# More weight slots, earlier splits and ScalarE affine factors in the first projection stage of a hybrid attention and RWKV-7 layer

### Which function is being tuned?

```python
h = rms_norm(x, pre_mix_g)
proj = h @ w_in                       # q | k | v | shifted z (rr, kr, vr, wd, ad, gd) | gates
z = z + (z_prev - z) * rwkv_shift
y_attn = sink_window_attention(q, k, v, attn_sinks, rel_bias)   # 16 query heads, 2 key heads
w_log = -softplus(-(w0 + tanh(wd) @ w_decay_up)) - 0.5
decay = exp(-exp(w_log))
a = sigmoid(a0 + ad @ w_aaa_up)
kk = heads(k * k_k); kk = kk / max(norm(kk), 1e-12)
k = k * (1 + (a - 1) * k_a)
# per step: S = S*w + (S @ -kk) x (kk*a) + v x k;  y = S @ r
merged = g0 * (y_attn @ w_branch[0]) + g1 * (y_rwkv @ w_branch[1])
x = x + rms_norm(merged @ w_out, post_mix_g)
x = x + rms_norm(relu(rms_norm(x, pre_ffn_g) @ w_ff_up)**2 @ w_ff_down, post_ffn_g)
```

### Which lines change?

Four `raw` slots and three slots of `whi` and `wlo` take the place of two each, the copy of slab n waits for the low part of slab n - 3, and slabs 0 to 3 are split before block 0. TensorE runs slab 2 right after slab 1, and after it the small product for the relative bias, which ran before slab 0; its copy out to memory (`beta_d`) is issued by ScalarE in block 0. The product of the own keys moves from behind block 7 to behind block 4, and the ring of query panels, which now shares space with `kvw`, is loaded from block 6. The factors of `bk` are made by two ScalarE operations (`ka`, `kb`); VectorE then multiplies twice by `k * exp(-cum)`. The low-rank products and the score matmuls go in an order in which four quadrants of 64x64 follow each other. The gain `pre_mix` is applied once with the scaling, and one square of x moves to VectorE. The diff, cut to its core (renamed semaphores of later stages are left out):

```diff
-    raw = at_kib("raw", [2, KC, P], 10)
-    whi = at_kib("whi", [2, KC, P], 18, F32R)
-    wlo = at_kib("wlo", [2, KC, P], 26, F32R)
+    raw = [at_kib(f"raw{i}", [KC, P], k) for i, k in enumerate((10, 14, 176, 180))]
+    whi = [at_kib(f"whi{i}", [KC, P], k, F32R) for i, k in enumerate((18, 22, 184))]
+    wlo = [at_kib(f"wlo{i}", [KC, P], k, F32R) for i, k in enumerate((26, 30, 188))]
...
-            after(sp, "w_lo", n - 1)
-            sp.dma_start(raw[:, n % 2], win_s[:, :, c0:c0 + P]).then_inc(S(f"w_raw{n % 2}"), 16)
+            after(sp, "w_lo", n - 3)
+            sp.dma_start(raw[n % 4][:], win_s[:, :, c0:c0 + P]).then_inc(S(f"w_raw{n % 4}"), 16)
...
-            if m == 1:
...
+            if m == 0:
+                sp.dma_start(oneh[0:32, :], onehot).then_inc(S("tab_in"), 16)
+                sp.dma_start(relb[0:32, :], rel_bias).then_inc(S("tab_in"), 16)
+                sp.dma_start(sinkT[:], sinks).then_inc(S("tab_in"), 16)
+            if m == 2:
...
-            if m == 3:
+            if m == 6:
+                sp.wait_ge(S("kv_mm"), 1)
...
-            pool.wait_ge(S("kp"), m + 1)
-            nc.gpsimd.tensor_copy(kpo[:, m, :], tmp["kp"][:, OWN:T]).then_inc(S("kpo"), 1)
+            pool.wait_ge(S("k_sh"), m + 1)
+            pool.wait_ge(S("ka"), m + 1)
+            TT(kpo[:, m, :], tmp["kS"][:, OWN:T], tmp["ka"][:, OWN:T], ALU.mult).then_inc(S("kpo"), 1)
...
-        pe.wait_ge(S("sqs"), KC - 1)
-        mm(bank(7), ones[:], sqs[:], start=True, stop=True).then_inc(S("rms0_mm"), 1)
-        pe.wait_ge(S("tab_in"), 48)
-        mm(bank(6)[0:16, 0:BETA], relb[0:32, :], oneh[0:32, :], start=True, stop=True).then_inc(S("rms0_mm"), 1)
+        for i in range(2):
+            pe.wait_ge(S("sqs"), (3, 7)[i])
+            r = mm(bank(7), ones[:], sqs[:, i, :], start=(i == 0), stop=(i == 1))
+        r.then_inc(S("rms0_mm"), 1)
...
+        pe.wait_ge(S("w_lo"), 3)
+        slab_mm(2, 3)
+        pe.wait_ge(S("tab_in"), 48)
+        mm(bank(6)[0:16, 0:BETA], relb[0:32, :], oneh[0:32, :], start=True, stop=True).then_inc(S("rms0_mm"), 1)
...
+        def own_keys():
+
+            pe.wait_ge(S("kvw_in"), 16 * 5)
+            pe.wait_ge(S("hown"), 1)
+            pe.wait_ge(S("beta_ev"), 1)
+            for g in range(2):
+                for kc in range(KC):
+                    mm(bank(6)[:, P * g:P * g + P], kvw[:, kc, P * g:P * g + P], hown[:, kc, :], start=(kc == 0),
+                       stop=(kc == KC - 1))
+            for kc in range(KC):
+                r = mm(bank(6)[:, 2 * P:3 * P], hown[:, kc, :], kvw[:, kc, 2 * P:], start=(kc == 0), stop=(kc == KC - 1))
+            r.then_inc(S("kv_mm"), 1)
...
-            mm(bank(1), wl[0:64, P * m:P * m + P], tl[0:64, :], start=True, stop=True).then_inc(S("w_mm"), 1)
             after(pe, "ta", m)
-            mm(bank(2), wl[64:128, P * m:P * m + P], tl[64:128, :], start=True, stop=True).then_inc(S("a_mm"), 1)
+            for i in range(2):
+                for e in range(2):
+                    o, rows = 64 * ((e + i) % 2), slice(64 * e, 64 * e + 64)
+                    r = mm(bank(1 + e)[o:o + 64, :], wl[rows, P * m + o:P * m + o + 64], tl[rows, :], start=True, stop=True)
+                    if i == 1:
+                        r.then_inc(S(("w_mm", "a_mm")[e]), 1)
...
+            if m == 4:
+                own_keys()
...
-            for oo in range(2):
-                for mm_ in range(4):
+            for mm_ in range(4):
+                for oo in range(2):
                     for e in range(2):
...
-            act.wait_ge(S(f"w_raw{n % 2}"), 16 * (n // 2 + 1))
-            after(act, "slab_mm", n - 1)
-            A(whi[:, n % 2], raw[:, n % 2], ACT.Copy).then_inc(S("w_hi"), 1)
+            act.wait_ge(S(f"w_raw{n % 4}"), 16 * (n // 4 + 1))
+            after(act, "slab_mm", n - 2)
+            A(whi[n % 3][:], raw[n % 4][:], ACT.Copy).then_inc(S("w_hi"), 1)
...
         act.wait_ge(S("par_in"), 16)
         for i in range(4):
             act.wait_ge(S(f"x_in{i}"), 16)
-            squares(2 * i, 2 * i + 2)
+            A(sqt[:, 2 * i, :], xs[:, 2 * i, :], ACT.Square).then_inc(S("sq0"), 1)
+            if i < 3:
+                A(sqt[:, 2 * i + 1, :], xs[:, 2 * i + 1, :], ACT.Square).then_inc(S("sq0"), 1)
...
-        x_hi(0, 2)
+        x_hi(0, 1)
         w_hi(1)
-        x_hi(2, KC)
-
+        x_hi(1, 5)
+        w_hi(2)
+        x_hi(5, KC)
+        w_hi(3)
...
         act.wait_ge(S("slab_mm"), 1)
         A(tl[:], bank(5), ACT.Copy, scale=par[:, OM_L:OM_L + 1]).then_inc(S("lora"), 1)
-        w_hi(2)
...
-            w_hi(3 + 2 * m)
...
                 k_scaled(0)
+                act.wait_ge(S("beta_ev"), 1)
+                act.dma_start(beta_t.ap(), beta[0:16, :].unsqueeze(1).to_broadcast([16, CH, BETA])).then_inc(S("beta_out"), 16)
             act.wait_ge(S("cum"), m + 1)
...
+            act.wait_ge(S("ta"), m + 1)
+            after(act, "kpo", m)
+            A(tmp["ka"][:], tmp["ta"][:], ACT.Identity, scale=col(H_KA, m), bias=col(OH_KA, m)).then_inc(S("ka"), 1)
+            A(tmp["kb"][:], tmp["ta"][:], ACT.Identity, scale=col(H_KK, m), bias=col(H_KK, m)).then_inc(S("kb"), 1)
             act.wait_ge(S("k_sh"), m + 1)
             after(act, "ss_mm", m // 4)
             if m == 0:
                 act.wait_ge(S("beta_out"), 16)
             A(sq[m % 4][:], tmp["kS"][:], ACT.Square, scale=col("k_k", m)).then_inc(S("sq"), 1)
+            w_hi(4 + 2 * m)
             act.wait_ge(S("slab_mm"), 2 * m + 3)
             A(vb[:, m, CH:], bank(3), ACT.Copy, scale=col(OM_V, m)).then_inc(S("v_sc"), 1)
-            w_hi(4 + 2 * m)
+            if m == 4:
+                act.wait_ge(S("kv_mm"), 1)
+                A(flat(kd), bank(6)[:, 0:2 * P], ACT.Copy).then_inc(S("kv_ev"), 1)
+                A(vtok[:], bank(6)[:, 2 * P:3 * P], ACT.Copy).then_inc(S("kv_ev"), 1)
+            w_hi(5 + 2 * m)
...
-            TT(xs[:, kc, :], xs[:, kc, :], rst0[:], M_).then_inc(S("x_sc"), 1)
+            STT(xs[:, kc, :], xs[:, kc, :], col("pre_mix", kc), rst0[:], M_, M_).then_inc(S("x_sc"), 1)
...
-            TT(wlo[:, n % 2], raw[:, n % 2], whi[:, n % 2].bitcast(F32), SUB).then_inc(S("w_lo"), 1)
-
-        for kc in range(1, KC):
-            add_square(kc)
+            after(dve, "slab_mm", n - 2)
+            TT(wlo[n % 3][:], raw[n % 4][:], whi[n % 3][:].bitcast(F32), SUB).then_inc(S("w_lo"), 1)
...
+        w_low(2)
         dve.wait_ge(S("lora"), 1)
         STT(tl[:, 1:T], bank(5)[:, 0:T - 1], par[:, MU_L:MU_L + 1], tl[:, 1:T], M_, A_).then_inc(S("lora"), 1)
-        w_low(2)
+        w_low(3)
+        dve.wait_ge(S("rms0_mm"), 2)
+        nc.vector.tensor_copy(beta[0:16, :], bank(6)[0:16, 0:BETA]).then_inc(S("beta_ev"), 1)
...
-            dve.wait_ge(S("ta"), m + 1)
-            after(dve, "kpo", m)
-            TS(t["kp"], t["ta"], col(H_KA, m), col(OH_KA, m), M_, A_).then_inc(S("ka"), 1)
             dve.wait_ge(S("k_sh"), m + 1)
-            STT(t["be"], t["ta"], 1.0, t["kS"], A_, M_).then_inc(S("aa"), 1)
-            dve.wait_ge(S("ka"), m + 1)
-            TT(t["kp"], t["kS"], t["kp"], M_).then_inc(S("kp"), 1)
-            dve.wait_ge(S("aa"), m + 1)
             dve.wait_ge(S("eWi"), m + 1)
+            TT(t["eWi"], t["kS"], t["eWi"], M_).then_inc(S("kE"), 1)
+            dve.wait_ge(S("eW1"), m + 1)
+            STT(chunks(atl[:, m, :]), chunks(t["kS"]), col(N_KK, m), eW1[:, :, 0:CH], M_, M_).then_inc(S("at_k"), 1)
+            dve.wait_ge(S("kE"), m + 1)
+            dve.wait_ge(S("kb"), m + 1)
             if m == 0:
                 dve.wait_ge(S("hown"), 1)
-            STT(bk[:, m, :, 0:CH], chunks(t["be"]), col(H_KK, m), chunks(t["eWi"]), M_, M_)
-            dve.wait_ge(S("kp"), m + 1)
-            TT(bk[:, m, :, CH:], chunks(t["kp"]), chunks(t["eWi"]), M_).then_inc(S("bk_k"), 1)
-            dve.wait_ge(S("eW1"), m + 1)
-            STT(chunks(atl[:, m, :]), chunks(t["kS"]), col(N_KK, m), eW1[:, :, 0:CH], M_, M_).then_inc(S("at_k"), 1)
-            if 3 + 2 * m < NSLAB:
-                w_low(3 + 2 * m)
+            TT(bk[:, m, :, 0:CH], chunks(t["eWi"]), chunks(t["kb"]), M_)
+            TT(bk[:, m, :, CH:], chunks(t["eWi"]), chunks(t["ka"]), M_).then_inc(S("bk_k"), 1)
+            if 4 + 2 * m < NSLAB:
+                w_low(4 + 2 * m)
             if m + 1 < KC:
                 decay(m + 1)
             dve.wait_ge(S("v_sc"), m + 1)
             STT(vb[:, m, CH + 1:], bank(3)[:, 0:T - 1], col("mu_v", m), vb[:, m, CH + 1:], M_, A_).then_inc(S("v_sh"), 1)
-            if 4 + 2 * m < NSLAB:
-                w_low(4 + 2 * m)
+            if 5 + 2 * m < NSLAB:
+                w_low(5 + 2 * m)
```

More of the change, by code:

```diff
@@ L110, in build @@
     tmp = {n: at_kib("t_" + n, [T], 136 + 2 * i) for i, n in enumerate(
-        ["kS", "tw", "cum", "", "eWi", "ta", "kp", "be"]) if n}
+        ["kS", "tw", "cum", "", "eWi", "ta", "ka", "kb"]) if n}
     sq = [at_kib(f"sq{j}", [T], k) for j, k in enumerate((152, 142, 198, 200))]
@@ L115, in build @@
```

(78 more changed lines are left out.)

### Where does the old version spend its time?

How to read it: one execution, slowest core, us unless ns; L and a number is a source line. 1 busy time by engine, 2 the same in 40 slices (tenths; PEclk the granted TensorE clock), 3 DMA queues, 4 the chain that set the end, 5 groups by cost and what they waited for, 6 DMA issues and landing times.

```text
span 501.6 us, 9949 instructions; the slowest of 8 cores (492.8 to 501.6 us)
## 1 busy us (share of the span) xinstructions
PE 429.7 (86%) x4374; PEld 291.0 (58%) x4374; DVE 234.2 (47%) x357; ACT 157.3 (31%) x260; POOL 55.5 (11%) x94
## 2 busy tenths in 40 slices
PE   0398999889999979739999989999987959999674
PEld 0175777667676643338778757899974433443221
DVE  3768667567847999966223212244423150100003
ACT  4636444634441200640320112266520120210001
POOL 8111112100100002650000000011200000000000
PEclk9999999989999989958999977799985988999998
DMA  8836475232007169911472332760039999999970
GB/s 199 183 65 133 129 194 159 58 85 84 0 8 207 23 165 255 271 53 44 129 211 98 103 112 86 223 221 2 3 86 308 308 320 300 312 315 322 313 281 24
DMA packets 61242, 80.19 MB, mean 160 GB/s; under 512 B 7632, under 2 KB 29552, under 8 KB 61200
## 3 DMA queue, kind: packets, MB, share of 16 engines
q1 hardware_dynamic: 58272, 77.31, 53.0%
q10 hardware_dynamic: 2928, 2.26, 2.4%
HBM read 78.22 MB, written 1.05 MB: 158 GB/s over the span
## 4 chain that ended last, share of the span: by engine, by line
PE 64%; DVE 18%; DMA 10%; ACT 4%; issue 3%; SPq 0%; DVEq 0%; ACTq 0%
PE PS L509 17%; PE PS L472 13%; PE PS L671 8%; DMA panel<-w_down 6%; PE PS L524 4%; PE PS L811 3%; PE PS L822 3%; DVE stmp L1314 2%; PE PS L631 2%; PE PS L758 2%; DVE Tt L1290 2%; DVE XX L1333 2%; DMA xs<-xT 2%; DMA raw<-w_in 2%; DVE XS L1317 2%
## 5 line engine op out<-in xcount | busy, mean ns | idle before, releaser
L472 PE MATMUL PS<-r1h,whi 128*128 128x512 f32 x136 | 56.1, 412 | 11.2 <-DVE r1l L1187 6.1
L472 PE MATMUL PS<-r1h,wlo 128*128 128x512 f32 x136 | 54.9, 404 | 0.0
L472 PE MATMUL PS<-r1l,whi 128*128 128x512 f32 x136 | 54.8, 403 | 0.0
L882 ACT ACTIVATE ytmp<-PS 128x512 f32<-128x512 f32 (+2 forms) x25 | 14.6, 584 | 126.9 <-PE PS L509 126.4
L509 PE MATMUL PS<-ring,hown 128*64 128x128 f32 (+3 forms) x252 | 48.3, 419 | 3.3 <-DMA ring<-w_in 3.3
L472 PEld LDWEIGHTS PS<-r1h,whi 128*128 128x128 f32 x136 | 26.7, 196 | 25.9 <-issue 19.6
L509 PE MATMUL PS<-panel,f 128*64 128x512 f32 x128 | 30.1, 601 | 10.0 <-DMA panel<-w_down 10.0
L509 PE MATMUL PS<-panel,hf 128*64 128x512 f32 x128 | 30.4, 621 | 1.7 <-issue 1.7
L524 PEld LDWEIGHTS PS<-fold,ytmp 128*128 128x128 f32 x176 | 23.5, 210 | 11.8 <-issue 9.7
L509 PEld LDWEIGHTS PS<-ring,hown 128*64 128x64 f32 (+1 forms) x252 | 17.6, 139 | 21.6 <-issue 16.0
L472 PEld LDWEIGHTS PS<-r1h,wlo 128*128 128x128 f32 x136 | 26.6, 196 | 5.9
(11 more groups left out here) (235 smaller groups left out, 753.7 us busy)
## 6 DMA issues: line engine op xcount, KB each, us to landing
ring<-w_in SPq DMA_DIRECT2D x32, 512.0 KB, 5.8
panel<-w_up SPq DMA_DIRECT2D x16, 1024.0 KB, 19.0
panel<-w_down SPq DMA_DIRECT2D x16, 1024.0 KB, 17.0
raw<-w_in SPq DMA_DIRECT2D x17, 512.0 KB, 5.2
ring<-w_br SPq DMA_DIRECT2D x8, 512.0 KB, 3.8
panel<-w_br SPq DMA_DIRECT2D x4, 1024.0 KB, 8.4
panel<-w_out SPq DMA_DIRECT2D x4, 1024.0 KB, 13.8
xs<-xT SPq DMA_DIRECT2D x4, 512.0 KB, 8.2
```

The source lines that it names most:

```text
L472: r = mm(bank(bank_), w[:, n % 2, kc, :], x[:, kc, :], start=(kc == 0 and k == 0), stop=(kc == KC - 1 and k == 2))
L882: A(ytmp[j % 2][0:k, 0:ncol], bank(6 + j % 2)[0:k, 0:ncol], ACT.Copy).then_inc(S("job_ev"), 1)
```

### How fast was the old version?

| what | value |
|---|---|
| time, median of 3 runs | 501.7 us (500.64 to 504.16) |
| the profiled execution's own span, slowest core | 501.6 us (all cores 492.8 to 501.6) |
| TensorE busy | 429.7 us, 86% |
| VectorE busy | 234.2 us, 47% |
| ScalarE busy | 157.3 us, 31% |
| chain that ended last, by engine | TensorE 64%, VectorE 18%, DMA 10%, ScalarE 4% |
| first slab matmul of TensorE; end of the last slab | 23.3 us; 141.7 us |
| one high part on ScalarE; one low part on VectorE | 1.05 us; 1.2 us |
| one 128x512 operation of ScalarE or VectorE | 0.63 to 0.75 us |

### Faster or slower?

New time over old: 1.0116, so slower.

| | before | changed |
|---|---|---|
| median time | 501.5 us (18 runs) | 507.34 us (18 runs) |
| ratio to before, 95% interval | | 1.0116 (1.0092 to 1.0139) |
| profiled span, slowest core | 501.6 us | 506.9 us |
| TensorE, VectorE, ScalarE busy | 429.7, 234.2, 157.3 us | 430.6, 225.3, 167.6 us |

The change costs 4.6 to 7.0 us by the interval. As meant, it took work from VectorE (8.9 us less busy) and gave it to ScalarE (10.3 us more); TensorE does as much as before and idles in other places.

A forecast was written before the change was run, and what follows sets the result against it. TensorE was taken to bound the first stage, from 23.3 to 141.7 us. The terms -4.7 + 3.8 - 1.9 + about 1 came near -1.8 us, passed on by later stages: 500 us, range 496 to 503.

The forecast's parts named there:

- The waits for a low part and the slow matmuls behind the longest one go, 4.7 us: First stage, TensorE: three split slots and four raw slots remove these waits and slow matmuls, saving some 4.7 us.
- Slab 3 still starts near 48 us, since slab 2 no longer covers the first low-rank chain: Block 0: with slab 2 run early, its 5.5 us no longer cover that chain, so slab 3 starts no earlier.
- The bias copy lands in 7 to 8 us: Block 0: the copy leaves at about 47 us and lands in an assumed 7 to 8 us, against 10.3 before.
- Slab 4 waits 3.6 us, for its high part: Block 0: slab 4's high part stands behind ScalarE's first square, which awaits the bias copy; slab 4 starts about 3.6 us late.
- The clock may fall for another 1.5 us: Block 0, with slab 4 starting late: a lower clock may cost another 1.5 us.
- Block 0 gives back 3.8 us in all: Block 0: late slab 4 and lower clock, less a 0.6 us wait, give back 3 to 4.5 us; 3.8 in the sum.
- The product of the own keys, moved forward, costs or saves nothing: Behind the slabs: 1 to 1.5 us of newly exposed inverse norms against the moved product, nothing net.
- The scores fall from 1.59 to about 0.9 us a group, and 1.9 us come of it: Scores: alternating quadrants shorten each group, but VectorE binds from the fifth group, so only some 1.9 us of idling goes.
- about 1: Last term of the forecast's sum, adding about 1 us; the prediction's text does not say what it covers.
- the start a gain of 0.5 us: Start of the kernel: a gain of 0.5 us.
- The way named for a slower end: Block 0: bias copy lands after 10.3 us or more, slab 4 is 7 us late at low clock; 504 us.

### Why was the prediction wrong?

The prediction was 500 us with a range of 496 to 503; the kernel takes 507.3 against 501.5 before. The step that failed is the price of block 0, the stretch from the first slab to slab 5: it was put at 3.8 us and came to 10.3. **Main cause: the copy of the bias table out to memory was moved into block 0, where ScalarE has to wait until it has landed before it may write the first square (the tile `sq[0]` is placed over the table `beta`, both at 152 KiB), and everything behind that wait, the split of slab 4 into its high and low parts and the drain of the accumulator bank of slab 2, which slab 4 writes next, comes late.** With that copy alone put back at the start, the changed kernel's ratio to the kernel before falls from 1.0116 to 0.9924, some 9.6 us; with that copy alone moved late, the kernel before slows to a ratio of 1.0097, by 4.9 us.

Point by point:

- *The waits for a low part and the slow matmuls behind the longest one go, 4.7 us.* Right in mechanism and nearly in size: from the start of slab 5 to the last slab 5.4 us were gained, and the waits for a low part are gone, 5.1 us with those of block 0. What makes the other 0.7 us of the 5.4 is not shown.
- *Slab 3 still starts near 48 us, since slab 2 no longer covers the first low-rank chain.* Right, it started at 48.97 us, 0.8 later than before. But the step left out what follows the idling it foresaw. The two pauses, one ahead of the low-rank products of block 1 and one ahead of slab 3, came to 2.2 us, and behind them the matmuls of slab 3 took 0.63 us instead of 0.39 until 52.5 us, so the slab took 7.2 us (48.97 to 56.2) where one at full clock takes 5.5. With slab 2 put back behind the low-rank products, the ratio fell by 0.7% with the copy early and by 0.8% with it late.
- *The bias copy lands in 7 to 8 us.* Wrong. It took 9.9 us, as it had at the start (10.3), and 10.5 to 11.4 us in the four kernels of the experiments, early or late. The prediction had the measured 10.3 and assumed less without a reason, and no run supports that. ScalarE waited 5.0 us.
- *Slab 4 waits 3.6 us, for its high part.* This is the step that failed worst. The wait was 5.8 us after a slab 3 that itself ended late, and it did not end with the split: the low part of slab 4 was written by 58.8 us, yet TensorE started at 62.1. Slab 4 writes the bank that holds slab 2. Though slab 2 was run early, that bank is still drained only in block 0: the copy by ScalarE at 57.5 stands behind the held square, and the shifted product by VectorE at 61.3 stands behind the split of slab 4 and the decays of block 1, which themselves wait for ScalarE's `tanh` at 59.0. The prediction followed one dependency of slab 4 and forgot the accumulator. With slab 2 put back and the copy still late the wait was 5.5 us, for the same bank. In all three kernels with the late copy, the old one among them, slab 4 started 6.2 to 6.5 us after the held square had, so the whole backlog behind the square counts, and not the high part alone.
- *The clock may fall for another 1.5 us.* Right, 1.9: slab 4 took 7.59 us against 5.7 for a later slab. The granted clock was 0.50, its lower level of 1.2 GHz, from 62 to 66 us, behind the pause of 5.8 us, and 0.96 and then 1.00, the level of 2.4 GHz, from 66 us on. The Trainium skill, page "TensorE: Matmul & The Clock Gate", part 1, section "What's actually happening", names 1.2 and 2.4 GHz as the two states that one will see, the lower one as the default, which activity releases. Matmuls of 512 columns started 0.43 us apart behind the pause and 0.23 us apart later, nearly two to one, which agrees.
- *Block 0 gives back 3.8 us in all.* It gave back 10.3 (first slab matmul to slab 5: 37.7 us before, 48.0 after). The pauses of 2.2 us, the slow matmuls of slab 3 (1.7), the wait ahead of slab 4 (5.8) and the slow matmuls of slab 4 (1.9) make 11.6 us; the kernel before had 2.3 us of waits there, and about 0.8 us more lies ahead, in slabs 0 to 2 and the bias product, which makes some 10.1. This one term, sized at well under half, turns the sum from a small gain to a loss.
- *The product of the own keys, moved forward, costs or saves nothing.* Right: from the last slab to the first normalisation the kernel before took 11.3 us with the keys inside, the changed one 6.0 without their 5.4. ScalarE's six DMA issues, which the keys no longer cover, took it 7.6 us (154.2 to 161.8) and made TensorE wait 0.9.
- *The scores fall from 1.59 to about 0.9 us a group, and 1.9 us come of it.* Half right. The order of quadrants does help, though less: 1.10 us a group, and about 1.0 us by the first transpose (12.9 us from the first normalisation before, 11.9 after). From there on VectorE binds, as forecast.

The sum by the rows is -0.5 + 10.3 - 5.4 - 1.0, which gives 3.4 us at the first transpose, where the forecast had about -1.8. The forecast's own sum ends in a term of "about 1" that its text does not account for: it calls the moved keys neutral and the start a gain of 0.5 us. The way named for a slower end, a copy that lands after 10 us and a slab 4 that starts 7 us late at the low clock, is close to what happened, though it was priced at 504 us and slower by over 1% was given a chance of 9%. The landing time of 10.3 us was known from the kernel before, so this is no bad luck.

**What stays open.** The shift of 3.4 us at that point is smaller than the 5.8 us of the end. Over all cores, the median start of the last product of the forward substitution (the later of the two times in the row of its line; the slowest cores of the kernel before and of the changed one are shown) and the end compare so:

```profile
L1314 DVE TENSOR_TENSOR stmp<-Tt,XS x15: 165/597/1736, 185.3 to 202.0; 128x4 f32<-128x4 f32 x1, 128x16 f32<-128x16 f32 x1, 128x36 f32<-128x36 f32 x1, 128x64 f32<-128x64 f32 x1
```

```profile
L1336 DVE TENSOR_TENSOR stmp<-Tt,XS x15: 165/592/1747, 188.7 to 205.4; 128x4 f32<-128x4 f32 x1, 128x16 f32<-128x16 f32 x1, 128x36 f32<-128x36 f32 x1, 128x64 f32<-128x64 f32 x1
```

| kernel | last product, median of 8 cores | shift | time, from the ratio to 501.5 us |
|---|---|---|---|
| before | 201.8 | | |
| changed | 204.7 | +2.9 | +5.8 |
| bias copy back | 197.2 | -4.6 | -3.8 |
| bias copy and slab 2 back | 193.7 | -8.1 | -7.2 |
| slab 2 back alone | 200.9 | -0.9 | +1.9 |
| old kernel, copy late | 206.6 | +4.9 | +4.9 |

Putting the copy back thus moves the last product by 7.5 of the 9.6 us. By these figures the kernels built from the change lose 0.8 to 2.9 us more in the later stages, where the program differs in names of semaphores only. The 0.8 and 0.9 us of the two kernels with the copy back lie within the intervals of their times; the 2.9 us of the changed kernel do not, and the 2.8 us of the one with slab 2 alone put back barely do not. The traces of the variants were taken beside slower runs of the kernel before (505.7 to 505.9 us), so a difference of a microsecond in this table means little. What the traces show in the later stages are pauses of TensorE for which no other engine answers, between 290 and 325 us on average 0.9 us a core before and 1.9 us in the changed kernel, with the low clock behind them (granted 0.50 from 315 to 325 us in the slowest core of the changed kernel). But the old kernel with the copy late has 1.5 us of them and loses nothing more in the later stages, and with both parts put back it is 1.8 us, so the pauses alone do not sort the kernels. Why they grow was not tried; the cause of this part stays open.

### What carries over to other kernels?

Before a DMA is moved later, find which buffer it reads and who next writes that buffer: the full landing time, as measured and without a discount, then stands in the in-order stream of that writer, and so does everything queued behind. For a matmul group that is run early, list all that its successors wait for, the drain of the accumulator bank as much as the operands, and follow each through every engine's program order. Behind a held instruction the whole backlog counts, here 6.2 us from the held square to the next slab. A stage with little idle time gains little from more slots, but a pause put into it costs its length and can cost slow matmuls behind it; 2.2 us of idling cost 1.7 us more here.

### What did the runs show of the hardware?

- The copy of the bias table (768 KB, from 16 partitions into memory) took 9.9 to 11.4 us to land in six kernels, though in one it left at 18.6 us with the DMA engines 0.82 busy and in another at 45.9 us with them 0.67 busy. The Trainium skill, page "DMA: Bandwidth & Descriptors", section "Anatomy of one DMA — SWDGE (gpsimd) path", has a fit for the GpSimd path of 2.0 us and 436 KB per us, by which 786,432 bytes would take an estimated 3.8 us; this copy, issued by ScalarE, took 2.6 to 3.0 times that, and the measurement decides.
- Pauses of 1.5 and 0.7 us that stood 1.1 us apart were followed by seven to eight matmuls at the lower clock, while in the kernel before a single pause of 1.4 us at the same place was followed by none.
- Four 64x64 quadrants in turn made a group of 32 score matmuls of 128 columns take 1.10 us instead of 1.59, not half. The low-rank products of a block, which already ran two row halves at once, took 1.1 us in the kernel before (38.84 to 39.91 us) and 1.09 us when cut into quadrants.
